# Causal attention taken two heads at a time, with the values as weights and the probabilities scaled before their transpose

**Profile.** One profiled execution on the slowest core, in us unless ns is written; L12 is line 12 of the kernel. 1 busy time (PEld: TensorE's weight loads), 2 busy tenths in 40 slices (PEclk: granted clock), 3 DMA queues, 4 the chain that ended last, 5 costly groups with the idle time before them and its releaser, 6 DMA issues. The chain is left out here.

```text
span 2388.5 us, 21704 instructions
## 1 busy us (share of the span) xinstructions
PE 2106.9 (88%) x8478; PEld 1460.7 (61%) x8481; DVE 1101.9 (46%) x1912; ACT 783.6 (33%) x1236; POOL 152.5 (6%) x154
## 2 busy tenths in 40 slices
PE   6979998887878599979999987879998859999995
PEld 3546664566667566758888873336643637777773
DVE  2142222546555233345455432392124357777774
ACT  2142222123131122234344330532224125555562
POOL 0000000112111000001010000000000010000001
PEclk9965558898986799979999998985699879999998
DMA  5410002100000123313323105120020169999994
GB/s 174 130 27 0 0 1 62 27 1 1 1 1 1 45 97 106 124 63 106 106 71 101 59 9 163 46 70 1 1 71 0 50 265 365 412 413 415 412 398 167
DMA packets 122397, 272.30 MB, mean 114 GB/s; under 512 B 22876, under 2 KB 73574, under 8 KB 107192
## 3 DMA queue, kind: packets, MB, share of 16 engines
q1 hardware_dynamic: 105600, 218.71, 25.1%
q0 software_dynamic: 7888, 28.88, 3.3%
q10 hardware_dynamic: 8808, 23.33, 2.5%
HBM read 245.17 MB, written 24.68 MB: 113 GB/s over the span
## 5 line engine op out<-in xcount | busy, mean ns | idle before, releaser
L219 DVE TENSOR_TENSOR cut<-w,cut 128x1024 fp32r<-128x1024 f32 x254 | 308.6, 1233 | 127.6 <-ACT cut L216 127.5
L216 ACT ACTIVATE cut<-w 128x1024 fp32r<-128x1024 f32 x254 | 263.5, 1055 | 193.3 <-PE bank L210 164.6
L210 PE MATMUL bank<-hT,w 128*128 128x512 f32 (+3 forms) x640 | 295.4, 614 | 21.3 <-DMA w<-in_w_in 11.1
L210 PE MATMUL bank<-h_hi,cut 128*128 128x512 f32 x960 | 307.2, 399 | 1.7 <-DVE cut L219 1.7
L210 PE MATMUL bank<-cut,hgT 128*128 128x512 f32 x936 | 231.0, 403 | 0.0
L210 PEld LDWEIGHTS bank<-hT,w 128*128 128x128 f32 (+3 forms) x640 | 118.2, 190 | 172.2 <-issue 161.6
L210 PEld LDWEIGHTS bank<-h_hi,cut 128*128 128x128 f32 x960 | 181.4, 189 | 46.5 <-DVE cut L219 2.2
L210 PEld LDWEIGHTS bank<-cut,hgT 128*128 128x128 f32 x936 | 175.4, 191 | 39.8
L210 PE MATMUL bank<-h_lo,cut 128*128 128x512 f32 x480 | 189.8, 396 | 0.0
L210 PE MATMUL bank<-w 128*128 128x128 f32 x1088 | 147.8, 296 | 36.1 <-ACT w L216 23.2
L210 PEld LDWEIGHTS bank<-w 128*128 128x128 f32 x1088 | 138.5, 208 | 55.1 <-ACT w L216 38.7
(11 more groups left out here) (413 smaller groups left out, 2953.5 us busy)
## 6 DMA issues: line engine op xcount, KB each, us to landing
w<-in_w_exp_gate SPq DMA_DIRECT2D x39, 1024.0 KB, 8.9
w<-in_w_exp_up SPq DMA_DIRECT2D x39, 1024.0 KB, 11.4
wd<-in_w_exp_down SPq DMA_DIRECT2D x39, 1024.0 KB, 12.9
w<-in_w_up SPq DMA_DIRECT2D x22, 1024.0 KB, 7.7
slot_out<-n_h ACTq DMA_DIRECT2D x39, 512.0 KB, 8.3
w<-in_w_in SPq DMA_DIRECT2D x5, 2048.0 KB, 9.0
w<-in_w_in SPq DMA_DIRECT2D x9, 1024.0 KB, 8.0
w<-in_w_out SPq DMA_DIRECT2D x4, 2048.0 KB, 7.8
```

The costliest lines, as they stand in the source:

```text
L210: return Done(self, self.e and self.e.matmul(out, lhsT, rhs, start=start, stop=stop, skip_group_check=loose))
L216: return Done(self, self.e and self.e.activation(out, in_, func, **kw))
L219: return Done(self, self.e and self.e.tensor_tensor(out, x, y, op))
```

**Starting point.**

| what | value |
| --- | --- |
| time, median of 3 executions | 2387.62 us (2386.93 to 2393.49) |
| the profiled execution: its time, its span | 2390.3 us, 2388.5 us |
| TensorE busy over the span | 2106.9 us (88%) |
| first block's attention units, 172 to 364 us: TensorE busy, granted clock | 192 of 192 us, 0.50 |
| in the same 192 us: VectorE, ScalarE, GpSimd busy | 57.8, 53.2, 0 us |
| turning the result, 364 to 374 us: TensorE busy, granted clock | 7.1 of 10 us, 0.50 |
| second block's attention units, 1612 to 1708 us: TensorE busy, granted clock | 95.3 of 96 us, 0.50 |
| in the same 96 us: VectorE, ScalarE, GpSimd busy | 24.7, 25.6, 0 us |

**Task.**

```python
# first block; head h = g * 4 + r uses the keys and values of group g
o_a[h] = gate[h, 0] * softmax(q[h] @ kc[g].T + bias) @ vc[g] \
       + gate[h, 1] * softmax(q[h] @ ks[g].T + bias) @ vs[g] \
       + gate[h, 2] * softmax(q[h] @ kw[g].T + bias) @ vw[g]
merged = sigmoid(gate_a) * (o_a @ w_proj_a) + sigmoid(gate_b) * (o_b @ w_proj_b)
# second block, mask: the selected causal keys
o_a[h] = softmax(q[h] @ k[h].T + bias + mask) @ v[h]
```

**Modification.** A step is now two heads ("sides") and one query tile: 32 steps in the first block, 16 in the second. The two score matmuls of a step stand one behind the other; their operands lie in partitions 0 to 63 and 64 to 127. The values are the weights (128 by 64) and the transposed probabilities stream through; the two heads' results go to partitions 0 to 63 and 64 to 127 of one bank, already in the layout that the next product wants, so the transposes of the result are gone. GpSimd multiplies the probabilities by gate over sum before their transpose, so that branches are added in the bank. The compressed branch's product is made in the same bank (`begin`), its probabilities scaled by VectorE. VectorE takes a reciprocal of the sums in each step. VectorE copies out side 0 and ScalarE side 1. The rows of `w_proj_a` are loaded in the new order of heads.

```diff
-def att_units(branches):
-    return [(b, i, h) for b in range(branches) for pair in ((3, 0), (2, 1)) for h in range(NH) for i in pair]
+def att_steps(branches):
+    return [(p, br, i) for p in range(NH // 2) for br in range(branches) for i in (3, 0, 2, 1)]
+DEEP = 5
...
 def score
-        bank = m.banks.take(pe, n, "score", u, among=(0, 1, 2))
-        done = pe.matmul(bank[:, 0:w], q(br, h)[:, i * P:(i + 1) * P], k(br, h)[:, 0:w], stop=not masked)
+        banks = [m.banks.take(pe, n, "score", s, side, among=(0, 1, 2, 3)) for side in range(2)]
+        for side in range(2):
+            done = pe.matmul(banks[side][:, 0:w], q(br, p, side)[:, i * P:(i + 1) * P], k(br, p, side)[:, 0:w],
+                             stop=not masked)
...
 def turn
-        pe.wait_ge("att_p", n, u)
+        for side in range(2):
+            bank = m.banks.take(pe, n, "turn", s, side, among=(4, 5))
+            pe.wait_ge("att_scaled", n, s)
+            for j in range(i + 1):
+                done = pe.transpose(bank[:, j * P:(j + 1) * P], b.pr[side][s % DEEP][:, j * P:(j + 1) * P], m.c("ident"))
...
 def combine
-            done = pe.matmul(bank[:, h * DH:(h + 1) * DH], b.pt[u % 3][:, j * P:(j + 1) * P], v(br, h, j),
-                             start=(j == 0), stop=(j == i))
+        for j in range(i + 1):
+            for side in range(2):
+                done = pe.matmul(bank[side * DH:(side + 1) * DH, i * P:(i + 1) * P], v(br, p, side, j),
+                                 b.pt[side][s % 2][:, j * P:(j + 1) * P], start=(j == 0 and not begin),
+                                 stop=(j == i), loose=True)
...
-def fm_pe(pe, m, n, o):
-    for f in range(4):
-        for t in range(TT):
-            done = pe.transpose(bank[:, t * P:(t + 1) * P], o[:, t, f * P:(f + 1) * P], m.c("ident"))
...
 att_dve
+            dve.wait_ge("att_p", n, s - 1)
+            dve.reciprocal(b.st[:, s - 1, 2, :], b.st[:, s - 1, 1, :]).then_inc("att_recip", n, s - 1)
...
+def att_pool(pool, n, b, gate=None):
+    for s, (p, br, i) in enumerate(b.steps):
+        w = (i + 1) * P
+        factor = b.st[:, s, 2, :]
+        pool.wait_ge("att_recip", n, s)
+        if gate:
+            factor = b.st[:, s, 3, :]
+            pool.tensor_tensor(factor, b.st[:, s, 2, :], gate(p, br, i), ALU.mult).settle()
+        for side in range(2):
+            x = b.pr[side][s % DEEP][:, 0:w]
+            done = pool.tensor_scalar(x, x, factor[:, side:side + 1], ALU.mult)
+        done.then_inc("att_scaled", n, s)
...
 nsa_pe
-            for g in range(NG):
-                done = pe.matmul(bank[:, g * DH:(g + 1) * DH], a.pcT[i][rows, g, :], a.vc[rows, g, :])
+    def begin(r, bank):
+        rows = slice(32 * r, 32 * r + NC)
+        for i in range(TT):
+            for g in range(NG):
+                pe.matmul(bank[g * DH:(g + 1) * DH, i * P:(i + 1) * P], a.vc[rows, g, :], a.pcT[i][rows, g, :],
+                          start=(i == 0), stop=False, loose=True)
```

More of the change, by code:

```diff
@@ L554, in few_act, with att_plan @@
     act.activation(rows[:, :], m.banks.of(key)[0:n, :], ACT.Copy).then_inc("few_rows", key).also("bank_free", key)
-def att_units(branches):
-    return [(b, i, h) for b in range(branches) for pair in ((3, 0), (2, 1)) for h in range(NH) for i in pair]
-def att_plan(m, ctx, n, branches):
+def att_steps(branches):
+    return [(p, br, i) for p in range(NH // 2) for br in range(branches) for i in (3, 0, 2, 1)]
+DEEP = 5
+def att_plan(m, ctx, n, branches, pt=None):
     b = Box()
-    b.sc, b.pr, b.pt = (m.many(ctx, f"{n}_{x}", q, [P, S]) for x, q in (("s", 3), ("p", 4), ("t", 3)))
-    b.st = m.sb(ctx, f"{n}_stat", [P, branches, TT, 2, NH])
-    b.units = att_units(branches)
-    return b
@@ L572, in att_pe, with att_ends, score @@
-def att_pe(pe, m, n, b, q, k, v, ready, mask=None):
-    def score(u):
-        br, i, h = b.units[u]
+    b.steps = att_steps(branches)
+    b.pr = [m.many(ctx, f"{n}_p{side}", DEEP, [P, S]) for side in range(2)]
+    b.pt = pt or [m.many(ctx, f"{n}_t{side}", 2, [P, S]) for side in range(2)]
+    b.st = m.sb(ctx, f"{n}_stat", [P, len(b.steps), 4, 2])
+    return b
+def att_ends(b, s):
+    return s + 1 == len(b.steps) or b.steps[s + 1][0] != b.steps[s][0]
+def att_pe(pe, m, n, b, q, k, v, begin=None, mask=None):
+    def score(s):
+        p, br, i = b.steps[s]
@@ L576, in score @@
         w = (i + 1) * P
-        bank = m.banks.take(pe, n, "score", u, among=(0, 1, 2))
-        for event in ready(br):
-            pe.wait_ge(*event)
         masked = mask and i > 0
-        done = pe.matmul(bank[:, 0:w], q(br, h)[:, i * P:(i + 1) * P], k(br, h)[:, 0:w], stop=not masked)
+        banks = [m.banks.take(pe, n, "score", s, side, among=(0, 1, 2, 3)) for side in range(2)]
+        for side in range(2):
+            done = pe.matmul(banks[side][:, 0:w], q(br, p, side)[:, i * P:(i + 1) * P], k(br, p, side)[:, 0:w],
+                             stop=not masked)
@@ L582, in score @@
         if masked:
             pe.wait_ge("sel_mask", i)
[L584 to L590, removed]
-        pe.wait_ge("att_p", n, u)
-        for j in range(i + 1):
-            done = pe.transpose(bank[:, j * P:(j + 1) * P], p[:, j * P:(j + 1) * P], m.c("ident"))
-        done.then_inc("att_turned", n, u)
@@ L616, in att_act @@
[L616 to L619, removed]
-            w = (i + 1) * P
[L621 to L634, removed]
@@ L637, in att_dve @@
[L637 to L660, removed]
@@ L663, in fm_pe @@
-def fm_pe(pe, m, n, o):
-    for f in range(4):
-        bank = m.banks.take(pe, n, "fm", f)
-        for t in range(TT):
-            pe.wait_ge("o", n, t)
-            done = pe.transpose(bank[:, t * P:(t + 1) * P], o[:, t, f * P:(f + 1) * P], m.c("ident"))
[L669 to L676, removed]
+            for side in range(2):
+                done = pe.matmul(banks[side][:, 0:w], m.eye_bf[:, :], mask[:, i, 0:w], start=False)
@@ new lines, in score, with turn, combine @@
+        done.then_inc("att_score", n, s)
+    def turn(s):
+        p, br, i = b.steps[s]
+        for side in range(2):
[3 more added lines that the diff above has]
+                done = pe.transpose(bank[:, j * P:(j + 1) * P], b.pr[side][s % DEEP][:, j * P:(j + 1) * P], m.c("ident"))
+            done.then_inc("att_turned", n, s, side)
+    def combine(s):
+        p, br, i = b.steps[s]
+        if s == 0 or b.steps[s - 1][0] != p:
+            bank = m.banks.take(pe, n, "out", p, among=(6, 7))
+            if begin:
+                begin(p, bank)
+        bank = m.banks.of(n, "out", p)
+        for side in range(2):
+            pe.wait_ge("att_pt", n, s, side)
+        for j in range(i + 1):
+            for side in range(2):
+                done = pe.matmul(bank[side * DH:(side + 1) * DH, i * P:(i + 1) * P], v(br, p, side, j),
+                                 b.pt[side][s % 2][:, j * P:(j + 1) * P], start=(j == 0 and not begin),
+                                 stop=(j == i), loose=True)
+        done.then_inc("att_out", n, s)
@@ new lines, in att_pe, with att_turned_out @@
+    for s in range(len(b.steps) + 4):
+        if s < len(b.steps):
+            score(s)
+        if 0 <= s - 3 < len(b.steps):
+            turn(s - 3)
+        if 0 <= s - 4 < len(b.steps):
+            combine(s - 4)
+def att_turned_out(e, m, n, b, s, side, copy):
+    w = (b.steps[s][2] + 1) * P
+    e.wait_ge("att_turned", n, s, side)
+    if s >= 2:
+        e.wait_ge("att_out", n, s - 2)
+    copy(b.pt[side][s % 2][:, 0:w], m.banks.of(n, "turn", s, side)[:, 0:w]).then_inc("att_pt", n, s, side).also(
+        "bank_free", n, "turn", s, side)
@@ new lines, in att_act @@
+def att_act(act, m, n, b, oT):
+    for s in range(len(b.steps) + 5):
+        if s < len(b.steps):
+            w = (b.steps[s][2] + 1) * P
+            for side in range(2):
+                x = b.pr[side][s % DEEP][:, 0:w]
+                act.wait_ge("att_s", n, s, side)
+                act.activation(x, x, ACT.Exp, scale=-1.0, bias=b.st[:, s, 0, side:side + 1],
+                               accum_out=b.st[:, s, 1, side:side + 1]).then_inc("att_p", n, s)
+        if 0 <= s - 3 < len(b.steps):
+            att_turned_out(act, m, n, b, s - 3, 1, lambda out, x: act.activation(out, x, ACT.Copy))
+        if 0 <= s - 5 and att_ends(b, s - 5):
+            p = b.steps[s - 5][0]
+            act.wait_ge("att_out", n, s - 5)
+            act.activation(oT[:, p, :], m.banks.of(n, "out", p)[:, :], ACT.Copy).then_inc("oT", n, p).also(
+                "bank_free", n, "out", p)
@@ new lines, in att_dve @@
+def att_dve(dve, m, n, b, big, head):
+    for s in range(len(b.steps) + 3):
+        if s < len(b.steps):
+            p, br, i = b.steps[s]
+            w = (i + 1) * P
+            for side in range(2):
+                bank = m.banks.of(n, "score", s, side)
+                dve.wait_ge("att_score", n, s)
+                if s >= DEEP:
+                    dve.wait_ge("att_turned", n, s - DEEP, side)
```

(94 more changed lines are left out.)

**Predicted.** TensorE, at 1.2 GHz, was taken to bound both attention stretches. About 49 us less in the first block and 23 in the second sum to 72, taking 2387.6 to about 2315 us; 8 in 10 between 2225 and 2350.

**Outcome.** Faster: a run takes 7.2% less time than it did.

The changed kernel takes 2217.39 us (median of 4, 2212.43 to 2220.61); its ratio to the kernel before, taken from the means, is 0.9278 (95% interval 0.9251 to 0.9306). That is 170 us less than the 2387.62 us of the kernel before.

A forecast was written before the change was run, and what follows sets the result against it.

The forecast's parts named there:

- the likeliest case that TensorE stays at 1.2 GHz: Both attention stretches: TensorE binds at 1.2 GHz, so only its own work counts; forecast about 2315 us.
- the rise to 2.4 GHz: Attention stretches: a denser array may get 2.4 GHz; VectorE, ScalarE and GpSimd would then bind, about 2235 us; chance 0.25.
- its sum of 72 us: Both attention stretches: first block about 49 us less, second, with half the steps, 23 less; 2387.6 to about 2315.
- 20 for the scores: First block's eight score groups, some 90 us, lose about 20 as scores of the two sides overlap.
- 27 for the values: First block's values, some 75 us, fall to about 48 with operands swapped and alternating sides overlapping all along.
- 2 for the compressed product: First block: the compressed product costs about 3 us more inside the steps and 5 less before them.
- 5 for the turning of the result: First block: turning the result takes 10 us and leaves a tail of about half.
- Overlap: TensorE: neighbouring matmuls on different array parts run side by side; twelve records took 1.13 us, in turn 2.7.
- three lengths of four: Scores of a step: one side's second record runs beside the other's first, leaving three lengths of four.
- under 2 us a step: GpSimd's scaling in the attention steps: two average under 2 us with the gate, from 1363 ns for 512 columns.
- harmless: GpSimd's scaling: a TensorE step stays above 4 us, and the scaling has three steps of slack.

**Why the prediction was wrong.**

**The main cause of the measured outcome is TensorE's clock.** Both attention stretches were bound by TensorE, and the change lifted its granted clock there from 0.50 (1.2 GHz) to 1.00 (2.4 GHz). The transposes of the probabilities, which the change leaves as they are, went from 50.6 to 25.9 us in the first block. In the second block the size of the clock's share was measured, from the first to the last transpose of probabilities: with the old order of units and only a burst of unused matmuls ahead of it, this stretch ran at 2.4 GHz and took 51.7 us instead of 94.4; with the whole change it takes 36.8. So 42.7 of the 57.6 us there go with the clock, and 15 with the rest: less work for TensorE, and more of it side by side.

**The part of the change that does it in the first block is the pairing of scores from the two row halves**, that is, with operands in partitions 0 to 63 and in 64 to 127. The kernel before, with the scores of two such heads issued one behind the other and the order and buffers that this needs, took 2236.80 us against 2393.56, 157 us less, and its first stretch went from 186.8 to 86.7 us. The same program with pairs from one and the same row half took 2340.39 us, and its first stretch stayed at 1.2 GHz and took 169.5 us; what it gained, 48 us against its kernel before, lies mostly in the second block, where the level rose in that order too. All the rest of the change (values as weights, scaling on GpSimd, no transposes of the result) brings another 19 us (2236.80 to 2217.39; the medians of the kernel before beside these runs lie between 2387.62 and 2393.56 us).

**The step that failed** was to take it as the likeliest case that TensorE stays at 1.2 GHz. The prediction named the rise to 2.4 GHz, gave it one chance in four and a time of about 2235 us, and built its sum of 72 us on the other case. The trace before showed the engine busy in 192 of 192 us at 0.50, and from that nothing could be read about which order of work would move the level; but an estimate could be made from it: if a stretch bound by TensorE takes half the time at 1.00, half of the 192 and 95 us, some 144 us, hung on the level, twice the 72 us of the sum. The range was cut too close as well: its low end of 2225 us left 10 us below that case's 2235, and the measured 2217.39 us lies 8 us under it. The sum has a slip besides: its terms for the first block, 20 for the scores, 27 for the values, 2 for the compressed product and 5 for the turning of the result, make 54 us, not 49. That is small against 170.

**Overlap: right in kind, mis-sized for scores.** That matmuls on different parts of the array run side by side was read from the trace and holds. The sum gave a pair of heads three lengths of four; measured at the same level, two heads' 512-key scores took 1.97 us where one head's took 2.07, so half is saved, not a quarter.

**Values: about right at the level it was made for, and worth far less at the other.** The prediction took 27 us off the first block because the two heads' values would alternate between the column halves (results in partitions 0 to 63 and in 64 to 127). With the scores of a step apart the first block stayed at 1.2 GHz, and there the values did fall from 74.5 to 41.4 us, by 33; the stretch, which now holds 7.9 us of the compressed product, became 18.7 us shorter (186.8 to 168.1). At 2.4 GHz little of that is left: with the values in order of heads instead of alternating, TensorE was busier (37.95 of 39 us against 36.75 of 39.5), the two stretches took 1.7 and 0.8 us more, and the kernel 2218.74 us against 2217.39. That fits GpSimd being busy in 37 of the 39.5 us, close behind TensorE. What overlap of both kinds is worth at 2.4 GHz is seen with both undone: four steps took 12.8 us instead of 9.9.

**GpSimd: right that it would not make the kernel slower, too low in price.** Its estimate was under 2 us a step; measured are 1563 ns for 128 by 512 and 603 ns for 128 by 128, so 2.2 us for two in the mean of the four widths, and about 0.3 more with the gate's small product and its wait. The prediction held it harmless because a step of TensorE stays above 4 us; at 2.4 GHz a step takes 2.5 us, and there four steps of the first block took 9.9 us with GpSimd busy in 37 of 39.5 us. For short rows it was near VectorE: VectorE took 557 ns for the scaling of 128 by 128 where it was given it, GpSimd 603 ns. At 128 by 512 GpSimd took 1563 ns, more than its own two-input operation's 1363 ns and than the 692 ns of VectorE's copy of that size. Without any scaling the kernel took 2206.22 us, so it costs some 11 us; the remaining pace is TensorE's own (37.55 of 38 us busy).

**Left open: what raises and holds the level.** With scores of the two row halves side by side all along, it rose in the first block every time, and in the kernel before with nothing but that pairing it was lost once for 6.9 us. Such scores are not the only way: with neither scores nor values side by side, but the values as weights in order of heads, it rose about 11 us later than in the changed kernel, and the kernel took 2264.39 us; with the scores apart and the values alternating, it did not rise in the first block (2324.48 us) and did in the second. After a burst, the old order held it for some 35 us in the first block and lost it after a 0.74 us wait of TensorE, though the changed kernel kept it through waits of 0.84 us; it held it through the second block. An added matmul in each unit of the old order left it at 1.2 GHz (2477.05 us). The runs show these orders and their levels, not the rule behind them.

**What to carry to other kernels.**

Where a stretch is bound by TensorE and its granted clock stands at 0.50, price every reordering twice, once at each level, and give the higher level a real weight: it was worth 43 of 58 us in the second block. Try the cheapest reordering first: pairing the scores of the two row halves, with more buffers but no change of the data flow, gave 157 us (2393.56 to 2236.80), where the whole change gave 170 (2387.62 to 2217.39). And once the level is up, look at once for the engine next in line; here it was GpSimd, at 2.2 to 2.5 us a step.

**What the runs showed of the hardware that was not expected.**

- TensorE was busy without a pause for 192 us of the kernel before and stayed at a granted clock of 0.50. With a full-array matmul added to each unit it stayed there too, and the time from the first to the last transpose grew from 187 to 244 us. In these runs the order of the work went with the level, and adding work between the units did not raise it.
- Added work made a kernel faster: eight unused matmuls ahead of each stretch took the kernel before from 2393.80 to 2337.23 us.
- The level was lost in the middle of steady work: in the kernel before with a burst ahead, the granted clock went from 1.00 (212 to 213 us) to 0.50 (from 216 us on) after a 0.74 us wait that ended at 212.7 us, and stayed there for the remaining 130 us of the stretch. The changed kernel kept 1.00 through waits of 0.84 us, so the wait alone does not explain it.
- GpSimd's scaling by a column took 603, 922, 1242 and 1563 ns for rows of 128, 256, 384 and 512: 2.5 ns per element of a row over a fixed 0.28 us ((1563 - 603) / 384, and 603 - 128 * 2.5).
